# A decoder trunk on eight cores: another merge of attention with its background, alternating MLP products, and input steps inside the order

## The diff under test

Three things change. First, the input blocks become steps of the list, in four buffers instead of three (the buffers lie in the upper half of the tile `big`): the norm of each tile follows its blocks, and two conv chunks of a tile of half A follow its norm; the first loads of the rings wm and wq come later. Second, beside attention the MLP's first product of group g+1 and second product of group g alternate step by step (mlp_mixed). Third, there attention and background are merged by merge_even, which picks the next step so that PE's columns of both lists together grow in proportion to the cost of the scans done.

```diff
-NXS, NOS = 3, 4
+NXS, NOS = 4, 4
+def mlp_mixed(l, half):
+    mm1 = [[("mm1", l, g, fc, ti) for fc in range(MLP_G) for ti in HALF[half]] for g in range(NG)] + [[]]
+    mm2 = [[("mm2", l, g, cb, ti) for cb in range(KC) for ti in HALF[half]] for g in range(NG)]
+    out = list(mm1[0])
+    for a, b in zip(mm1[1:], mm2):
+        at = [(0.9 * i / len(a), s) for i, s in enumerate(a)] + [(0.1 + 0.9 * i / len(b), s) for i, s in enumerate(b)]
+        out += [s for _, s in sorted(at, key=lambda x: x[0])]
+    return out
+def pe_cost(s):
+    kind = s[0]
+    if kind == "z":
+        return row_units(s[2], s[4])[s[6]][3] + 60
+    if kind == "o":
+        return 190 * len(row_blocks(s[2], s[4]))
+    if kind == "qkv":
+        return TILES[s[5]][1] * 8
+    return bg_cost(s)
+def merge_even(fg, bg, last=1.0):
+    scans = sum(map(fg_cost, fg))
+    done, ahead = 0.0, 0.0
+    for s in fg:
+        done += fg_cost(s)
+        if done <= last * scans:
+            ahead += pe_cost(s)
+    rate = (ahead + sum(map(pe_cost, bg))) / (last * scans)
+    out, i, j, scan, pe = [], 0, 0, 0.0, 0.0
+    while i < len(fg) or j < len(bg):
+        if j >= len(bg) or (i < len(fg) and pe >= rate * scan):
+            s = fg[i]
+            scan += fg_cost(s)
+            i += 1
+        else:
+            s = bg[j]
+            j += 1
+        pe += pe_cost(s)
+        out.append(s)
+    return out
 def build_order():
-    order = norm_steps((0, "mix"), "A")
-    order += merge(conv_steps(0, "A"), norm_steps((0, "mix"), "B"), bg_cost, bg_cost)
...
+    blocks = [("in", b) for b in range(16)]
+    order = [("meta",)] + blocks[:4]
+    order += merge(norm0(0), blocks[4:7], bg_cost, lambda s: 1)
+    order += merge(begin(0), norm0(1), bg_cost, bg_cost)
+    order += merge(begin(1), blocks[7:10] + norm0(2), bg_cost, lambda s: max(bg_cost(s), 2000))
+    order += merge(begin(2), blocks[10:13] + norm0(3), bg_cost, lambda s: max(bg_cost(s), 2000))
+    order += merge(conv_steps(0, "A")[6:], blocks[13:] + norm0(4), bg_cost, lambda s: max(bg_cost(s), 2000), last=0.6)
     order += conv_steps(0, "B")
     order += out_steps(0, "A")
     for l in (0, 2):
...
-        mlp_b = mlp_steps(l, "B")
+        mlp_b = mlp_mixed(l, "B")
         order += merge(norm_steps((a, "mix"), "A"), mlp_b[:40], bg_cost, bg_cost)
-        order += merge(attn_a, mlp_b[40:] + norm_steps((a, "mix"), "B"), last=0.88)
+        order += merge_even(attn_a, mlp_b[40:] + norm_steps((a, "mix"), "B"), last=0.9)
...
-        order += merge(attn_b[i:], out_steps(a, "A") + norm_steps((a, "mlp"), "A") + mlp_steps(a, "A"), last=1.02)
+        order += merge_even(attn_b[i:], out_steps(a, "A") + norm_steps((a, "mlp"), "A") + mlp_mixed(a, "A"), last=1.02)
...
+FIRST_LOADS = {"wc": -1, "wm": INDEX["cin", 0, 3, 0], "wq": INDEX["cin", 0, 5, 0]}
 def loads_at():
...
-            i = -1 if n < RING[r] else INDEX[LAST_USE[LOADS[r][n - RING[r]]]]
+            i = FIRST_LOADS[r] if n < RING[r] else INDEX[LAST_USE[LOADS[r][n - RING[r]]]]
...
+        with ExitStack() as ph:
+            big_low = sb("big_low", [128, 4 * T], BF16, ph)
+            xs = [sb(f"xs{i}", [128, D], F32, ph) for i in range(NXS)]
         big = sb("big", [128, KC, T], BF16)
```

More of the change, by code:

```diff
@@ L256, in build_order, with norm0, begin @@
 def build_order():
-    order = norm_steps((0, "mix"), "A")
-    order += merge(conv_steps(0, "A"), norm_steps((0, "mix"), "B"), bg_cost, bg_cost)
+    def norm0(ti):
+        steps = norm_steps((0, "mix"), half_of(ti))
+        return [s for s in steps if s[2] == ti]
+    def begin(ti):
+        return [("cin", 0, c, ti) for c in range(2)]
+    blocks = [("in", b) for b in range(16)]
[5 more added lines that the diff above has]
+    order += merge(conv_steps(0, "A")[6:], blocks[13:] + norm0(4), bg_cost, lambda s: max(bg_cost(s), 2000), last=0.6)
     order += conv_steps(0, "B")
@@ L331, in free_event @@
     kind = s[0]
+    if kind == "in":
+        return ("in_act", "in_dve")[sec], s[1]
+    if kind == "meta":
+        return "in_meta", 0
     if kind == "ss":
@@ L352, in assign_banks @@
             ring = list(range(8))
-        need = 3 if kind == "cin" else int(kind in ("mm1", "mm2", "out", "qkv", "o", "outp") or (kind == "ss" and s[3] == 0))
+        need = 3 if kind == "cin" else 2 if kind == "in" else int(kind in ("mm1", "mm2", "out", "qkv", "o", "outp", "meta") or (kind == "ss" and s[3] == 0))
         for sec in range(need):
@@ L361, in assign_banks @@
                 last[b] = (s, 2 - sec)
+            elif kind == "in":
+                bank[s, sec] = b
+                last[b] = (s, sec)
             elif kind == "ss":
@@ L537, in build @@
             uh = sb("uh", [128, KC, 2], F32, ph)
-            xs = [sb(f"xs{i}", [128, D], F32, ph) for i in range(NXS)]
             ms = sb("ms", [NMETA, D], F32, ph)
@@ L609, in bank_free, with pe_meta, pe_input @@
                 e.wait_ge(S[sem], at(sem, ev))
-        def pe_input(e):
+        def pe_meta(e, s):
             e.wait_ge(S["const"], 64)
             e.wait_ge(S["metas"], 16)
+            bi = BANK[s]
             for k in range(KC):
-                ins = e.transpose(psum[0][:, k * NMETA:(k + 1) * NMETA], ms[0:NMETA, k * 128:(k + 1) * 128],
+                ins = e.transpose(psum[bi][:, k * NMETA:(k + 1) * NMETA], ms[0:NMETA, k * 128:(k + 1) * 128],
                                   identf[0:NMETA, 0:NMETA])
             ins.then_inc(S["tmeta"], mark("tmeta", 0))
[L618 to L631, removed]
+            freed[bi] = free_event(s)
+        def pe_input(e, s):
+            b = s[1]
+            i = b % NXS
+            e.wait_ge(S[f"xin{i}"], 16 * (b // NXS + 1))
+            for half in range(2):
+                bi = BANK[s, half]
+                bank_free(e, bi)
+                for q in range(4):
+                    k = half * 4 + q
+                    ins = e.transpose(psum[bi][:, q * 128:(q + 1) * 128], xs[i][:, k * 128:(k + 1) * 128], identf[:, :])
+                ins.then_inc(S["tin"], mark("tin", (b, half)))
+                freed[bi] = free_event(s, half)
         def pe_ss(e, s):
@@ L781, in pe_program @@
         def pe_program(e):
-            pe_input(e)
-            does = {"ss": pe_ss, "cin": pe_conv, "out": pe_out, "mm1": pe_mm1, "mm2": pe_mm2, "qkv": pe_qkv,
+            does = {"meta": pe_meta, "in": pe_input, "ss": pe_ss, "cin": pe_conv, "out": pe_out, "mm1": pe_mm1, "mm2": pe_mm2, "qkv": pe_qkv,
                     "z": pe_scores, "o": pe_values, "outp": pe_output}
@@ L790, in pe_program, with act_input @@
                         freed[u % 4] = ("scan", ZS[s[1]][u])
[L793 to L799, removed]
+        def act_input(e, s):
+            b = s[1]
+            e.wait_ge(S["tin"], at("tin", (b, 0)))
+            col = 128 * (15 - b)
+            e.activation(out=hT[:, 0:4, col:col + 128],
+                         in_=psum[BANK[s, 0]][:, 0:512].rearrange("p (k t) -> p k t", t=128),
+                         func=AF.Copy).then_inc(S["in_act"], mark("in_act", b))
         def act_square(e, s):
@@ L943, in act_program @@
         def act_program(e):
-            act_input(e)
-            does = {"sq": act_square, "rstd": act_rstd, "cin": act_conv, "mm1": act_relu, "qkv": act_qkv, "z": act_keep, "oe": act_values,
+            does = {"in": act_input, "sq": act_square, "rstd": act_rstd, "cin": act_conv, "mm1": act_relu, "qkv": act_qkv, "z": act_keep, "oe": act_values,
                     "outp": act_output}
@@ L954, in act_program, with dve_meta, dve_input @@
                         act_load(e, r, n, w)
-        def dve_input(e):
+        def dve_meta(e, s):
             e.wait_ge(S["tmeta"], at("tmeta", 0))
             e.tensor_copy(out=hT[:, :, SEQ:T],
-                          in_=psum[0][:, 0:KC * NMETA].rearrange("p (k t) -> p k t", t=NMETA)).then_inc(
+                          in_=psum[BANK[s]][:, 0:KC * NMETA].rearrange("p (k t) -> p k t", t=NMETA)).then_inc(
                 S["in_meta"], mark("in_meta", 0))
[L962 to L967, removed]
+        def dve_input(e, s):
+            b = s[1]
+            e.wait_ge(S["tin"], at("tin", (b, 1)))
+            col = 128 * (15 - b)
+            e.tensor_copy(out=hT[:, 4:8, col:col + 128],
+                          in_=psum[BANK[s, 1]][:, 0:512].rearrange("p (k t) -> p k t", t=128)).then_inc(
+                S["in_dve"], mark("in_dve", b))
         def dve_norm(e, s):
@@ L1068, in dve_program @@
         def dve_program(e):
-            dve_input(e)
-            does = {"hn": dve_norm, "cin": dve_conv, "out": dve_resid, "mm2": dve_resid, "one": dve_one, "z": dve_scan,
+            does = {"meta": dve_meta, "in": dve_input, "hn": dve_norm, "cin": dve_conv, "out": dve_resid, "mm2": dve_resid, "one": dve_one, "z": dve_scan,
                     "outp": dve_output}
```

## The computation

```python
D_MODEL, SEQ, DEPTH, N_META, N_HEADS, D_FF = 1024, 2048, 4, 16, 16, 4096   # batch 8

def rmsnorm(x, g):
    return x * rsqrt(mean(x * x, -1) + 1e-6) * g

def short_conv_mixer(h, w_in, conv_w, w_out):
    gate_b, gate_c, val = split(h @ w_in, 3)
    conv = causal_depthwise_conv(gate_c * val, conv_w)      # 3 taps
    return (gate_b * conv) @ w_out

def stick_breaking_attention(q, k, v):                      # for each block of 128 queries
    z = q @ k.T / sqrt(64)
    log_1m = where(causal, log_sigmoid(-z), 0)
    tail = sum(log_1m) - cumsum(log_1m)
    return where(causal, exp(log_sigmoid(z) + tail), 0) @ v

def reference(x, meta_tokens, ...):
    h = concatenate([meta, x], axis=1)                      # 2064 tokens
    for i in range(DEPTH):
        mixer = short_conv_mixer if i % 2 == 0 else stick_breaking_mixer
        h = h + mixer(rmsnorm(h, ...), ...)
        h = h + square(relu(rmsnorm(h, ...) @ w1)) @ w2
    return rmsnorm(h, final_norm)[:, N_META:]
```

## Baseline

| what | value |
|---|---|
| time, median of 3 runs | 3864.31 us (3860.31 to 3865.78) |
| profiled execution: its time, span of its slowest core | 3867.08 us, 3865.5 us |
| busy share of PE (TensorE), DVE (VectorE), ACT (ScalarE), POOL (GpSimd) | 89%, 68%, 47%, 40% |
| chain that ended last, share by engine | PE 67%, DVE 12%, issue 7%, DMA 6%, ACT 4%, POOL 2% |
| mean granted TensorE clock of the cores | 0.954 to 0.959 |

### One profiled run, no edit

The page is one execution under the profiler, slowest core; times in us unless marked ns, Lnnn a source line. Parts: engine busy times, 40 slices in busy tenths (PEclk is TensorE's granted clock), DMA queues, the critical chain, the costliest instruction groups (busy, mean ns, idle before and its releaser), DMA issues.

```text
span 3865.5 us, 81357 instructions; the slowest of 8 cores (3842.2 to 3865.5 us)
## 1 busy us (share of the span) xinstructions
PE 3454.8 (89%) x22320; PEld 1868.3 (48%) x22320; DVE 2641.8 (68%) x3697; ACT 1810.6 (47%) x3899; POOL 1536.1 (40%) x1824
## 2 busy tenths in 40 slices
PE   5999998888777999988999999989886889999798
PEld 3555554444334454444655555444443444454455
DVE  3763444777789888986467344558778889889634
ACT  2105344555455665543421433455555475655343
POOL 1221010556566666661112100136666666666110
PEclk7999999999878999999999999999997889999899
DMA  6676663889967788877767566469996868887575
GB/s 129 58 74 105 122 120 96 150 158 163 133 123 124 126 138 136 136 114 74 103 84 74 86 117 121 99 128 167 154 162 123 132 112 132 134 143 115 110 100 98
DMA packets 1055636, 461.46 MB, mean 119 GB/s; under 512 B 833632, under 2 KB 1014240, under 8 KB 1055216
## 3 DMA queue, kind: packets, MB, share of 16 engines
q0 software_dynamic: 333568, 155.21, 34.8%
q1 hardware_dynamic: 689392, 208.76, 30.6%
q10 hardware_dynamic: 32256, 92.29, 7.7%
HBM read 376.40 MB, written 65.60 MB: 114 GB/s over the span
## 4 chain that ended last, share of the span: by engine, by line
PE 67%; DVE 12%; issue 7%; DMA 6%; ACT 4%; POOL 2%; DVEq 0%; ACTq 0%; POOLq 0%; SPq 0%
PE ps L688 20%; PE ps L703 17%; DVE rem L1055 9%; PE ps L654 9%; PE ps L716 7%; PE ps L673 6%; DMA rows_t<-rows_w 4%; PE ps L740 4%; PE ps L759 3%; POOL rows_w L1128 2%; DVE hT L994 2%; PE ps L641 2%; ACT ps L922 1%; DMA xs<-x 1%; DVE hn L985 1%
## 5 line engine op out<-in xcount | busy, mean ns | idle before, releaser
L1128 POOL TENSOR_TENSOR rows_w<-rem 128x452 bf16<-128x452 f32 (+19 forms) x1440 | 1210.4, 842 | 769.4 <-DVE rem L1055 746.3
L994 DVE TENSOR_TENSOR hT<-ps,hT 128x432 f32<-128x432 f32 (+1 forms) x1440 | 816.1, 578 | 601.6 <-PE ps L703 474.6
L1055 DVE TENSOR_TENSOR_SCAN rem<-ps,rem,cbf_s 128x414 f32<-128x414 f32 (+11 forms) x896 | 968.7, 1081 | 191.2 <-ACT ps L922 114.0
L703 PE MATMUL ps<-big,wm 128*128 128x432 bf16 (+1 forms) x5120 | 999.7, 339 | 63.5 <-DVE hT L994 59.3
L688 PE MATMUL ps<-hn,wm 128*128 128x432 bf16 (+1 forms) x5120 | 962.9, 340 | 11.8 <-DVE hn L985 6.5
L922 ACT ACTIVATE ps<-ps 128x452 f32<-128x452 f32 (+19 forms) x1440 | 664.9, 481 | 506.2 <-PE ps L740 497.9
L703 PEld LDWEIGHTS ps<-big,wm 128*128 128x128 bf16 x5120 | 486.5, 98 | 495.5 <-issue 144.0
L688 PEld LDWEIGHTS ps<-hn,wm 128*128 128x128 bf16 x5120 | 498.8, 98 | 415.9 <-issue 38.0
L1055 DVE TENSOR_TENSOR_SCAN rem<-ps,cbf_s 128x475 f32<-128x475 f32 (+16 forms) x544 | 489.8, 900 | 166.1 <-ACT ps L922 119.3
L740 PE MATMUL ps<-kT,qz 128*128 128x452 bf16 (+19 forms) x1440 | 453.9, 345 | 121.2 <-DVE rem L1055 119.0
L857 ACT ACTIVATE rt<-ps 128x432 f32<-128x432 f32 (+1 forms) x640 | 327.7, 512 | 443.9 <-PE ps L688 425.9
(11 more groups left out here) (51 smaller groups left out, 1374.3 us busy)
## 6 DMA issues: line engine op xcount, KB each, us to landing
wm<-mlp_w POOLq DMA_DIRECT2D x192, 512.0 KB, 6.6
keep_m<-wm ACTq DMA_DIRECT2D x64, 512.0 KB, 6.1
wm<-keep_m ACTq DMA_DIRECT2D x64, 512.0 KB, 4.4
wc<-conv_w_in POOLq DMA_DIRECT2D x96, 256.0 KB, 6.6
wq<-attn_w_qkv POOLq DMA_DIRECT2D x48, 256.0 KB, 5.8
keep_q<-wq ACTq DMA_DIRECT2D x48, 256.0 KB, 2.4
wq<-keep_q ACTq DMA_DIRECT2D x48, 256.0 KB, 3.8
wm<-conv_w_out POOLq DMA_DIRECT2D x16, 512.0 KB, 5.7
```

The source lines that it names most:

```text
L703: ins = e.matmul(psum[bi][:, 0:w], lhsT=view[:, k, c0:c0 + 128], rhs=big[:, 4 * (g % 2) + k, t0:t0 + w], start=k == 0, stop=k == MLP_G - 1)
L994: e.tensor_tensor(out=hT[:, cb, t0:t0 + w], in0=psum[BANK[s]][:, 0:w], in1=hT[:, cb, t0:t0 + w], op=ALU.add).then_inc(S["resid"], mark("re ...
L1055: e.tensor_tensor_scan(out=rem[u % NREM][0:nq, 0:n + 1], data0=psum[u % 4][0:nq, 0:n + 1], data1=masked, initial=start, op0=ALU.mult, op1= ...
L1128: e.tensor_tensor(out=wrow[half][i][0:nq, w0:w0 + n], in0=rem[u % NREM][0:nq, 0:n], in1=rem[u % NREM][0:nq, 1:n + 1], op=ALU.subtract).the ...
```

## Timing with the edit

The kernel now needs 1.1% more time.

The changed kernel takes 3910.28 us (median of four executions, 3908.39 to 3963.89; three of them up to 3912.04), against 3865.05 us before. The ratio is 1.0113, with a 95% interval of 1.0097 to 1.0130: slower by 45 us. The profiled execution took 3912.04 us (its slowest core has a span of 3910.5 us).

The account below looks back on a forecast made before the run. TensorE (PE), busy 89% of the span, was taken as the busiest engine. From 3864 us, 25 us for the start and 28 us for alternating products came off, giving 3811 us, range 3755 to 3865.

Parts of the forecast that it names:

- the thin windows at the end of half A: Attention beside the MLP: windows with PE busy only 32 to 33 of 50 us were expected to stay.
- The step on evenness: Attention beside the MLP: alternating products avoids bursts on DVE and ScalarE, saving 2% of 700 us per layer, 28 us for both.
- The step on the start: Kernel start: six conv steps (26 us) move into time PE waits through, with perhaps a 5 us stall; 25 us off.
- The rival: MLP weights in the three-slot ring come late, PE stalls; perhaps 90 us would show, giving 3875 us; chance of slower 0.13.

## Looking back

### Why the prediction was wrong

**The outcome and its cause.** The kernel became 45 us slower (ratio 1.0113), where 3811 us, 53 us faster, had been forecast. The main cause is the new merge beside half A of the two attention layers: it changes how much background each chunk of scans gets (a chunk is one pair of heads; half A of a layer has eight). The stretch from the first to the last scan of half A grew from 447 and 444 us to 469 and 466 us, 44 us for both, and everything else together by nothing. With the old merge put back in half A alone, the products still alternating, the stretches took 452 and 446 us. With the old merge's background in each chunk and the new merge only inside the chunks, they took 445 and 448 us. The reverse exchange, the new shares in the old order, took 480 and 473 us. So it is the shares that cost, not the order within a chunk.

**The step that failed.** The sum had a term for the start (25 us) and one for alternating the MLP's products (28 us), and none for the new merge: its cost was put at nothing without a reason. The one remark that touches it, that the thin windows at the end of half A would stay because the nominal cost of a norm was kept, looked at the cost function and not at what the new merge counts. The thin windows did stay, and a new thin stretch came at the beginning. It could be read from the code: the first steps of the attention list are 9 x 3456 columns with no scan among them, and in the merged list 19 of the first chunk's 42 scans stand ahead of the first MLP step.

**How it costs.** Attention has nine matmul steps for queries, keys and values ahead of its first score. The new merge counts their columns as PE's progress, though no scan has been done, and gives no MLP step for the first 18 us of scans. The first chunk then holds 33.4 us of PE's columns (counted at 2.4 GHz from the list, by the kernel's own costs) instead of 41.1, and takes 51 us in both kernels: PE waits there for scans, and on core 4 its granted clock fell to 0.75 in the first 19 us, where it was 1.00 before. The 8 us of MLP go into later chunks; in layer 1 the MLP ends 30 us later, and the norms of half B, which before were done 3 us ahead of the last chunk, end 16 us inside it. That chunk took 56.7 us instead of 46.6, and the six between took 11 us more together. Over the stretch of layer 1 PE was idle 85.3 us instead of 78.0, and busy 383.3 us instead of 369.1. Only 3 us of that busy time are more columns (325.8 instead of 322.6); the time lost to a lower clock (the sum of time x (1 - granted clock)) rose from 31.6 to 43.9 us.

**What is only partly explained.** With the nine steps not counted, 5 and 7 us of the 22 in each layer came back, no more, even when the norms were also moved ahead of the last chunk (4 and 8 us). So the missing start and the late norms, which the paragraph above names, do not add up to the whole loss. In that last run new stalls stood in the first two chunks of layer 1: they took 121 us instead of the 106 us of the kernel before, PE waited 9.8 us instead of 1.5 for the DMA transposes of attention weights, and 5.8 us were lost to a lower clock, where none had been. The longest such wait, 7.1 us on one core, was for a transpose that landed while three weight loads were in flight. Two schedules whose first chunk differs by 3 us of columns (45.5 and 42.3) took 60 and 52 us for it. So shares of a few steps decide whether such a stall falls, and no rule for that was found. That these stalls come from the weight loads was seen by their times, not tested.

**The step on evenness.** The prediction took 2% of 700 us per layer off for alternating the products, since VectorE's additions and ScalarE's work would then meet no bursts: 28 us. No run shows this gain. With the old merge the alternation brought nothing (452 and 446 us against 447 and 444 with neither change). With the new merge it is not the loss either: with the products one after the other again, the stretches took 474 and 472 us on four cores, where the changed kernel took 465 and 464. In half B, where the new merge acts too, the scans took 590 and 593 us instead of 594 and 593, and the steps behind them gave that back.

**The step on the start.** 25 us were forecast, since six conv steps would run in time that PE waits through. They did run early: the first began at 40 us instead of 83. But the conv of layer 0 ended at 260.6 us instead of 258.3. No run undoes the change at the start alone; what follows is read from the traces. Chain of the changed kernel at the start (start us, us, what; L1061 is the end of a norm, L730 a conv step):

```profile
35.85 4.15 DVE hn L1061 x7
...
40.35 6.17 PE ps L730 x24
...
56.66 4.73 DVE hn L1061 x8
...
61.74 7.40 PE ps L730 x24
```

What PE waited for between 25 and 110 us (core 4; L629 transposes the input, L641 and L717 sum the squares of a norm), the kernel before and then the changed one:

```profile
PE ps L629 <- DMA xs<-x: 16.6, 5, 7.2
PE ps L641 <- ACT hsq L815: 7.7, 12, 1.9
```

```profile
PE ps L730 <- DVE hn L1061: 20.0, 3, 6.9
PE ps L717 <- ACT hsq L890: 8.5, 12, 2.3
```

PE's wait for input (16.6 us) became a wait for norms (20.0 us, one for each tile of half A). ScalarE's squares of a tile stand in the list among the conv steps of the tile before, and its copies for those wait for PE, so each tile runs norm, conv, norm, conv in series. The six conv steps took 4.5 to 7.4 us each on the slowest core, where the granted clock was 0.74 to 0.78 between 25 and 100 us, instead of the 4.38 us that the prediction had read from steps at 1.00. The last five input blocks, put behind these steps, landed at 73 to 106 us; before, the last landed at 62 us. So the 25 us were worth nothing (2 us the other way). The term left out was that work of the list that is moved forward moves other work back, on engines that go through the list in order.

**The rival.** The strongest way to a slower time was that weights would come late, since two tiles of the ring are in use at once: 90 us was its price, 3875 us its time (90 us on top of 3811 would be 3901 us; the text does not say how it comes to 3875). In the traces PE's waits for weights of this ring rose from 0.5 to 12.3 us in the whole span (mean of the cores), 3 us of them in the two stretches of half A, where the whole loss lies. So the waits were real and small, and the slower time did not come from them: the landing was sized well (6.8 us, forecast 6.6), the share that shows on the path was not.

**The range.** 3755 to 3865 us had its upper end at the time before, though 13% were given to slower. Two changes of order were added up as gains, and each turned out to be worth about nothing; the third, the merge, could lose, and was not looked at.

### What to carry to other kernels

A merge that paces one list by the progress of the other must not count work that comes before the pacing starts: measure from the first paced step, and read off, for each stage, how much background each part gets before building it. Look above all at the place where the paced engine starts, and at whether the filler's own serial tail (norms here) can still hide. Putting these two places right was not enough here, so compare the shares of every part with those of a schedule that is known to be good. When work is put ahead in a list that several engines walk in order, list for every engine what now stands behind it.

### What the runs showed of the hardware

The time to land of a DMA transpose of attention weights grows with what else is in flight. In the stretch of layer 1 of the changed kernel it was 2.3 us in the mean (372 transposes of all cores) when no other kind of transfer was in flight at its issue, 3.6 us with one (223) and 6.0 us with two (126); before the change it was 2.4, 3.6 and 4.6 us, so the number alone does not settle it. Transposes above 8 us: 4.5 per core, none in the kernel before. The Trainium skill, DMA: Bandwidth & Descriptors, section "Issuing engines are not separate DMA queues", says that transfers started by ScalarE, SyncE and GpSimd run on the same 16 engines and interleave; the trace agrees as far as it goes, since the transposes come from SyncE, the loads beside them from GpSimd and ScalarE, and the transposes land later beside them.

A short gap of work costs twice, once as idle time and once as clock: in the 19 us without background the granted clock was 0.75 on core 4, that is, part of them were spent at 1.2 instead of 2.4 GHz, and eight matmuls took 3.03 instead of 1.62 us. Over the stretch of layer 1, 7 us more of idle time went with 12 us more lost to the clock.
